# Throwaway matmuls, a paired first gather and half chunks in a mixer and mixture-of-experts block

## The edit

After the turns of the first x columns TensorE does eight more throwaway matmuls. ScalarE copies the first four strided column chunks of x to contiguous tiles (into the buffers of the hidden values), and the first quad's gathers of these chunks read the copies. The first eight chunks are gathered, evicted (now all by VectorE) and used in pairs, with one chunk of a pair gathered ahead. In the last step down matmuls of the third and fourth hidden chunks wait for their own half of a weight chunk, and the third one of the next group goes ahead of the combination. The last add of the dense part is released per token block, one reduction replaces two adds in the final norm, and the output is scaled and stored in six parts, not four.

```diff
...
     selG = temp(TB * P).rearrange("p (m n) -> p m n", m=TB)
     selWT = temp(T)
     hidden, hT4 = (temp(512) for _ in range(2))
+    x_first = [v.rearrange("q (m c p) -> q m c p", m=TB, c=2) for v in (hT4, hidden)]
     outJ = at(B_X + TEMPS - 2048, 2048).rearrange("p (m d) -> p m d", m=TB)
 
 
...
     s_e, s_hS = sem("silu_ready"), sem("hidden_ready")
     s_ht, s_hT = sem("hidden_turned"), sem("hiddenT_ready")
     s_yn = sem("y_bank_done")
+    s_last0, s_xc = sem("last_piece_first_rows_done"), sem("first_chunks_copied")
+    s_half = [sem(f"last_chunk{n}_half_landed") for n in range(4)]
     s_yd, s_ya = sem("y_by_dve"), sem("y_by_act")
     s_comb, s_add = sem("combined"), sem("added")
     s_fss, s_xg = sem("final_squares"), sem("times_final_gain")
...
                     for c in range(2):
                         src = w_down_q[bass.ds(q, 1), :, :, 2 + c, e * 512:(e + 1) * 512].rearrange(
                             "q p e n -> p (q e) n")
-                        sp.dma_start(slot[:, :, c, :], src).then_inc(landed[s], 16)
+                        sp.dma_start(slot[:, :, c, :], src).then_inc(s_half[e] if c == 0 else landed[s], 16)
 
         load_quad(0)
         sp.wait_ge(s_steps, 3)
...
         with sp.Fori(1, last) as it:
             load_quad(it)
         load_quad(last, final=True)
-        for m in range(TB):
+        for n, (m, c0, width) in enumerate(((0, 0, 512), (0, 512, 512), (1, 0, 1024))):
             for k in range(2):
-                sp.wait_ge(s_out[k], m + 1)
-                cols = slice(k * 1024, (k + 1) * 1024)
+                sp.wait_ge(s_out[k], n + 1)
+                cols = slice(k * 1024 + c0, k * 1024 + c0 + width)
                 sp.dma_start(out_rows[:, m, cols], outS[:, m, cols]).then_inc(s_store, 16)
-        sp.wait_ge(s_store, 16 * 2 * TB)
+        sp.wait_ge(s_store, 16 * 6)
 
     @block.gpsimd
     def _(pool):
...
                                       src[:, m, c * P:(c + 1) * P], ident)
             mm.then_inc(s_turned, 1)
 
-        def piece(i, c, kc, banks, start, stop):
+        def piece(i, c, kc, banks, start, stop, first_half=None):
 
             pe.wait_ge(s_wl, i * PT + (c + 1))
             b = c % AHEAD
...
                 pe.matmul(o, xH[:, kc, cols], wH[b], start=start, stop=False)
                 pe.matmul(o, xL[:, kc, cols], wH[b], start=False, stop=False)
                 mm = pe.matmul(o, xH[:, kc, cols], wL[b], start=False, stop=stop)
+                if m == 0 and first_half is not None:
+                    mm.then_inc(first_half, 1)
             mm.then_inc(s_pu, 1)
 
 
...
             turn_rows(x0, j, 4 + j % 4)
 
         turn_x(0)
+        for _ in range(8):
+            pe.matmul(ps[:, 7, 0:P], ident, ident, start=True, stop=True)
         pe.wait_ge(s_gtT, 1)
 
         for c in range(PT):
...
                     piece(12, c, c // 2, (bank, bank + 2), c < 2, c >= PT - 2)
                 else:
                     bank = 4 + c // KC
-                    piece(13, c, c % KC, (bank, bank + 2), c % KC == 0, c % KC == KC - 1)
+                    piece(13, c, c % KC, (bank, bank + 2), c % KC == 0, c % KC == KC - 1,
+                          s_last0 if c == PT - 1 else None)
 
         for m in range(TB):
             pe.wait_ge(s_x2, 7 + m)
...
         def step(it, final=False):
 
 
-            def gather(b, ks=range(4)):
+            def gather(b, ks=range(4), signal=True, ahead=False):
                 for k in ks:
                     bank = 3 if b == 0 and k < 2 else 4 + b
+                    if not ahead and b == 1 and k >= 2:
+                        bank = 6
                     for m in range(TB):
-                        mm = pe.matmul(ps[:, bank, k * P:(k + 1) * P], x_chunks[:, m, 4 * b + k, :], selG[:, m, :],
+                        rows = x_chunks[:, m, 4 * b + k, :]
+                        if not ahead and b == 0:
+                            rows = x_first[k // 2][:, m, k % 2, :]
+                        mm = pe.matmul(ps[:, bank, k * P:(k + 1) * P], rows, selG[:, m, :],
                                        start=(m == 0), stop=(m == 1), skip_group_check=True)
-                if ks.stop != 2 or b == 0:
+                if signal:
                     mm.then_inc(s_gath, 1)
 
             def combine(k):
...
                 pe.wait_ge(s_sel, 1)
                 pe.wait_ge(s_yd, 1)
                 pe.wait_ge(s_ya, 1)
+                pe.wait_ge(s_xc, 1)
                 gather(0, range(0, 2))
-                keep_busy(8)
+                pe.wait_ge(s_xc, 2)
+                gather(0, range(2, 3), signal=False)
+                keep_busy(4)
 
             for i in range(4):
 
                 half, up = i // 2, i % 2
-                if i == 0:
-                    pe.wait_ge(s_xd, 3 * it + 1)
+                if isinstance(it, int):
+                    if i == 0:
+                        pe.wait_ge(s_xd, 1)
+                    elif i == 2:
+                        pe.wait_ge(s_xd, 5)
+                elif i == 0:
+                    pe.wait_ge(s_xd, 3 * it + 3)
                 elif i == 2:
-                    pe.wait_ge(s_xd, 3 * it + 3)
+                    pe.wait_ge(s_xd, 3 * it + 5)
                 if isinstance(it, int) and i == 0:
                     mlanded(pe, it, 0)
                 else:
                     for e in range(QUAD):
                         mlanded(pe, it, 4 * i + e)
                 for c in range(8):
-                    if isinstance(it, int) and i == 0 and c == 2:
-                        gather(0, range(2, 4))
-                        gather(1, range(0, 2))
-                    if i == 0 and c == 2:
-                        pe.wait_ge(s_xd, 3 * it + 2)
-                    if isinstance(it, int) and i == 0 and c == 4:
-                        gather(1, range(2, 4))
-                    if c == 4 and up == 0:
-                        pe.wait_ge(s_xa, 2 * it + (half + 1))
+                    if isinstance(it, int) and i == 0:
+                        if c == 2:
+                            gather(0, range(3, 4))
+                            gather(1, range(0, 1), signal=False)
+                            pe.wait_ge(s_xd, 2)
+                        if c == 4:
+                            gather(1, range(1, 2))
+                            gather(1, range(2, 3), signal=False)
+                            pe.wait_ge(s_xd, 3)
+                        if c == 6:
+                            gather(1, range(3, 4))
+                            pe.wait_ge(s_xd, 4)
+                    if not isinstance(it, int) and i == 0 and c == 2:
+                        pe.wait_ge(s_xd, 3 * it + 4)
+                    if c == 4 and i == 0 and not isinstance(it, int):
+                        pe.wait_ge(s_xa, 2 * it)
+                    if c == 4 and i == 2:
+                        pe.wait_ge(s_xa, 2 * it + 1)
                     if isinstance(it, int) and i == 0 and c in (2, 4, 6):
                         mlanded(pe, it, c // 2)
                     kc = 8 * half + c
...
                 pe.wait_ge(s_yd, 2 * it + 1)
                 pe.wait_ge(s_ya, 2 * it + 1)
                 pe.wait_ge(s_add, 8 * it + 4)
-                gather(0, range(0, 2))
-                gather(0, range(2, 4))
+                gather(0, range(0, 2), ahead=True)
+                gather(0, range(2, 4), ahead=True)
                 for b in range(1, 4):
-                    gather(b)
+                    gather(b, ahead=True)
             pe.wait_ge(s_hT, it + 1)
             pe.wait_ge(s_sw, it + 1)
             if not final:
-                pe.wait_ge(s_xd, 3 * it + 6)
-                pe.wait_ge(s_xa, 2 * it + 4)
+                pe.wait_ge(s_xd, 3 * it + 8)
+                pe.wait_ge(s_xa, 2 * it + 3)
 
             def down(c, n):
 
...
                     combine(k)
                 return
 
+            pe.wait_ge(s_half[0], 16)
+            down(2, 0)
             for n in range(4):
-                mlanded(pe, it, 20 + n, more=1)
-                down(2, n)
+                mlanded(pe, it, 20 + n)
                 down(3, n)
+                if n < 3:
+                    pe.wait_ge(s_half[n + 1], 16)
+                    down(2, n + 1)
                 combine(2 * n)
                 combine(2 * n + 1)
 
...
                     dve.wait_ge(s_x2t, j + 1)
                     dve.tensor_copy(x2T[:, 2 * j:2 * j + 2, :].rearrange("p c t -> p (c t)"),
                                     ps[:, bank, :]).then_inc(s_2d, 1)
+        dve.wait_ge(s_last0, 1)
+        add_out(1, 1, 0)
         dve.wait_ge(s_pu, G_D + 2 * PT + AHEAD)
-        for m in range(TB):
-            add_out(1, 1, m)
+        add_out(1, 1, 1)
         dve.wait_ge(s_x2t, 7)
         dve.tensor_copy(x2T[:, 12:14, :].rearrange("p c t -> p (c t)"), ps[:, 2, :]).then_inc(s_2d, 1)
         dve.wait_ge(s_acc, 3)
...
                     if m == 1:
                         link(ins)
                 dve.wait_ge(s_rs, H + 2)
```

(32 more changed lines are left out.)

## What the kernel has to compute

```python
h = rmsnorm(x, mix_norm_g[l])
proj = h @ w_in[l]
...
merged = (jax.nn.sigmoid(g_sb) * (o_sb @ w_branch_sb[l])
          + jax.nn.sigmoid(g_da) * (o_da @ w_branch_diff[l]))
x = x + merged @ w_out[l]
h2 = rmsnorm(x, ffn_norm_g[l])
x = x + hierarchical_moe(h2, ...)
... # tokens sorted by expert into blocks xblk of expert e
(jax.nn.silu(xblk @ w_gate[e]) * (xblk @ w_up[e])) @ w_down[e]
...
...
return rmsnorm(x, final_norm_g)
```

## The kernel as it stood

| | before |
|---|---|
| median of 3 runs (range) | 1621.22 us (1619.38 to 1622.51) |
| the profiled execution: its own time, its span | 1622.48 us, 1620.6 us |
| PE busy, share of the span | 1282.8 us, 79% |
| DVE, ACT busy | 540.0 us, 416.6 us |
| DMA traffic, mean | 529.14 MB, 327 GB/s |
| chain that ended last: PE, DMA, DVE, SPq | 58%, 37%, 2%, 1% |

### Profiler output for the unedited kernel

How to read it: one execution, slowest core, us unless ns; L and a number is a source line. 1 busy time by engine, 2 the same in 40 slices (tenths; PEclk the granted TensorE clock), 3 DMA queues, 4 the chain that set the end, 5 groups by cost and what they waited for, 6 DMA issues and landing times.

```text
span 1620.6 us, 18545 instructions
## 1 busy us (share of the span) xinstructions
PE 1282.8 (79%) x7038; PEld 818.5 (51%) x7038; DVE 540.0 (33%) x1024; ACT 416.6 (26%) x800; POOL 37.2 (2%) x62
## 2 busy tenths in 40 slices
PE   8999999999999999999747647647648648558445
PEld 7888888887887888856214214114114115124111
DVE  5655558766767666421200200200200201101003
ACT  4544445656566555411000000000000000000001
POOL 2000001010000000000000000000000000000001
PEclk9999999999999999999978878869778879879778
DMA  9655545444434656799999999999999999999996
GB/s 334 226 193 207 190 173 208 156 156 147 149 138 150 246 188 233 295 374 431 431 430 432 429 432 432 430 432 432 430 432 432 429 433 432 430 433 431 430 428 247
DMA packets 77340, 529.14 MB, mean 327 GB/s; under 512 B 4624, under 2 KB 5344, under 8 KB 53616
## 3 DMA queue, kind: packets, MB, share of 16 engines
q1 hardware_dynamic: 76528, 524.88, 79.2%
q0 software_dynamic: 768, 3.65, 0.6%
HBM read 526.42 MB, written 2.10 MB: 326 GB/s over the span
## 4 chain that ended last, share of the span: by engine, by line
PE 58%; DMA 37%; DVE 2%; SPq 1%; issue 1%; ACT 1%; DVEq 0%; ACTq 0%
DMA arena<-in_w_up 21%; PE ps L571 13%; PE ps L573 12%; DMA arena<-in_w_down 12%; PE ps L572 12%; PE ps L903 9%; PE ps L943 5%; DMA arena<-in_w_gate 3%; SPq L476 1%; PE ps L855 1%; PE ps L867 1%; PE ps L561 0%; PE ps L834 0%; DVE split L1015 0%; PE ps L777 0%
## 5 line engine op out<-in xcount | busy, mean ns | idle before, releaser
L903 PE MATMUL ps<-arena,late 128*32 128x512 f32 x1776 | 276.6, 705 | 154.1 <-DMA arena<-in_w_up 152.8
L1015 DVE TENSOR_TENSOR split<-arena,split 128x512 fp32r<-128x512 f32 x448 | 307.1, 694 | 227.3 <-ACT split L1522 225.0
L571 PE MATMUL ps<-split 128*128 128x512 f32 x896 | 359.4, 401 | 4.8 <-DVE split L1015 2.7
L573 PE MATMUL ps<-split 128*128 128x512 f32 x896 | 351.2, 392 | 0.0
L572 PE MATMUL ps<-split 128*128 128x512 f32 x896 | 350.8, 392 | 0.0
L1522 ACT CAST split<-arena 128x512 fp32r<-128x512 f32 x448 | 274.7, 622 | 269.1 <-PE ps L573 268.2
L903 PE MATMUL ps<-late 128*32 128x512 f32 x264 | 133.0, 677 | 93.0 <-DMA arena<-in_w_gate 93.0
L903 PEld LDWEIGHTS ps<-arena,late 128*32 128x32 f32 x1776 | 70.5, 127 | 262.8 <-issue 173.7
L571 PEld LDWEIGHTS ps<-split 128*128 128x128 f32 x896 | 169.3, 189 | 39.4 <-issue 4.1
L573 PEld LDWEIGHTS ps<-split 128*128 128x128 f32 x896 | 169.2, 189 | 36.8
L572 PEld LDWEIGHTS ps<-split 128*128 128x128 f32 x896 | 169.5, 189 | 32.6
(11 more groups left out here) (259 smaller groups left out, 644.0 us busy)
## 6 DMA issues: line engine op xcount, KB each, us to landing
arena<-in_w_up SPq DMA_DIRECT2D x61, 2048.0 KB, 20.0
arena<-in_w_down SPq DMA_DIRECT2D x52, 2048.0 KB, 23.3
arena<-in_w_gate SPq DMA_DIRECT2D x48, 2048.0 KB, 21.3
arena<-in_w_in SPq DMA_DIRECT2D x39, 2048.0 KB, 7.5
late<-in_w_gate SPq DMA_DIRECT2D x15, 2048.0 KB, 13.0
arena<-in_w_out SPq DMA_DIRECT2D x8, 2048.0 KB, 7.7
late<-in_w_down SPq DMA_DIRECT2D x8, 2048.0 KB, 15.1
arena<-in_w_branch_sb SPq DMA_DIRECT2D x4, 2048.0 KB, 7.8
```

Source lines behind the costliest of these rows:

```text
L571: pe.matmul(o, xH[:, kc, cols], wH[b], start=start, stop=False)
L573: mm = pe.matmul(o, xH[:, kc, cols], wL[b], start=False, stop=stop)
L903: mm = pe.matmul(ps[SLOTS * e:SLOTS * e + SLOTS, up, :], xgT[:, kc, SLOTS * e:SLOTS * e + SLOTS], expert_words(it, i, e, c), start=(kc == ...
L1015: dve.tensor_tensor(wL[b], piece_of_ring(c), wH[b].bitcast(F32), ALU.subtract).then_inc(s_wl, 1)
```

## Forecast, written ahead of the run

Four places, each on a different limit: TensorE bounds the dense stage, DMA at 431 GB/s paces from 750 us. Sum 2.4 + 4.0 + 0.6 + 1.5 + 0.4 = 8.9 us, so 1612.5 us, range 1608.5 to 1617.5 us.

## Timing with the edit

Run time stayed within half a per cent, down by 0.48%.

| | before | after |
|---|---|---|
| median of 5 runs (range) | 1620.91 us (1618.66 to 1622.51) | 1613.27 us (1612.28 to 1614.24) |
| the profiled execution: its own time, its span | 1622.48 us, 1620.6 us | 1614.09 us, 1612.3 us |

The ratio of the runs is 0.9952, with a 95% interval of 0.9941 to 0.9963: the kernel became 7.8 us faster (6.0 to 9.6 us). The two traced executions differ by 8.3 us.

What follows compares the result with a forecast made beforehand.

Steps and rivals of the forecast that it cites:

- the first quad: Expert stage's first quad: ring slots free about 1 to 5 us earlier, DMA shortage of 4.9 us cut by 4.0 us.
- the last step: Kernel's end: half-chunk down matmuls under the previous copy save 0.8 us twice, say 1.5 us; finer output 0.4 us.
- the slower kernel: Start and end: throwaways stay 0.24 us each, overrun by 1.2 us; DMA shortage stays, stores cost 1 us; 1624 us, chance 0.02.
- the start: Before the first split piece: eight throwaway matmuls fill TensorE's 2.68 us idle gap; full clock saves 2.4 us, carried onward.
- the split add: Before the router: splitting the add-out is worth about 0.6 us.

## Afterwards

### Why the prediction was right

The kernel takes 1613.27 us where 1612.5 was forecast, and each part of the sum can be checked by itself. Two figures of the forecast don't follow from its own terms: 1621.2 less 8.9 us is 1612.3, not 1612.5 us, and the slower kernel, with 1.2 and 1 us more, would have taken 1623.4, not 1624 us.

**The main cause.** Three gains of like size add up, each measured in a kernel that has it alone: the first quad's gathers in pairs from contiguous rows (0.9984 of the time before, 2.6 us), the throwaway matmuls at the start (0.9986, 2.3 us) and the last step by half chunks with finer output (0.9982, 2.9 us). The three sum to 7.8 us, which is what the whole change gives (0.9952); each has an interval of about 1.6 us either way, so that the sum agrees so well is luck, the more so as a fourth gain, the split add's 0.6 us, is in none of the three. The traces divide the 8.30 us into 2.85 us at the start, 0.58 us at the split add, 3.63 us in the first quad and 2.06 us in the last step and the output, less 0.74 us lost before the last step's first combination and 0.08 us in two other stretches. The largest is the first quad: from the first gather to the landing of the up weights 36.8 us instead of 40.4, as DMA moves 413 GB/s there instead of 348.

**The start, forecast at 2.4 us.** The step was that matmuls in TensorE's 2.68 us idle gap keep it at full clock for the first two pieces, and that the dense stage carries the gain on. With them alone the fourth group of transposes of x came at 17.59 us instead of 20.21. Right: 2.6 us (2.9 in the full change, where the first piece also began 0.3 us earlier), and none was lost on the way. The size depends on the execution one compares with: of five traces without these matmuls three have that group at 19.9 to 20.2 us and two at 19.0 to 19.1, and against those two the gain is 1.4 to 1.7 us. The Trainium skill, "TensorE: Matmul & The Clock Gate", section "What's actually happening", has the low clock as the default state, which activity releases; the traces agree, with 0.43 us a matmul behind the gap and 0.23 us where it is filled.

**The first quad, forecast at 4.0 us.** The step was that ring slots come free 1 to 5 us earlier and 4 of the 4.9 us that DMA is short are won back. The mechanism is right: counted from the first gather, the first late up load was issued 5.7 us earlier and the last one 4.3 us. The size was 3.6 us, and 3.4 us with this part alone, where TensorE was 4.3 us ahead, so each microsecond on TensorE was worth about 0.8 at the landing. The forecast was 0.4 us too high here and, against the same pair of traces, 0.5 us too low at the start; that the two cancel is luck.

Its parts can be read from the time between the first gather and the landing of the up weights. Without any of this change it was 40.4 to 40.7 us where TensorE fell to half clock behind its wait for ScalarE. It was 38.7 us with twelve throwaway matmuls in that wait, and 39.0 us in a trace that kept full clock there without them: full clock is worth 1.4 to 1.9 us. With the chunks gathered and used in pairs, still from strided rows, it was 38.2 us, 0.5 to 0.8 us less; this holds the four throwaway matmuls fewer behind the first gather, 0.44 us of TensorE's time. With contiguous rows as well it was 36.8 to 37.0 us, 1.2 to 1.5 us less. The forecast had contiguous rows at 0.11 us an instruction; they took 0.13 us (1.60 us for twelve, 2.87 us strided).

One line shows the weight loads of all gathers of the changed kernel (ns min/median/max of one; only the first quad's first chunks are contiguous):

```profile
L868 PEld LDWEIGHTS ps<-arena x512: 186/311/315, 697.5 to 1463.0; 128*128 128x128 f32 x171
```

With strided gathers the least is 291 ns. The strided rows step by 16 float32 words. The Trainium skill, "SBUF — State Buffer", section "Door 1: The DMA port swizzle", says that reads which cross to a new 16-byte line with each element pay a penalty, and puts the free stride at 4 float32 words; the 186 against 311 ns agree.

**The split add, forecast at 0.6 us.** The step was that VectorE adds the first token block while TensorE does the second one's last products. From the last dense matmul to the first gather it took 11.12 us instead of 11.70, in both traced kernels that have it. Right.

**The last step, forecast at 1.5 + 0.4 us.** The step was that a group's third-chunk down matmuls run under the copy of the group before, which brings two of the last three groups 0.8 us nearer, and that finer output gives 0.4 us. From the first combination to the last add 15.42 us instead of 16.87, 1.45 us; from there to the end 0.6 us. Inside, the second group came 0.83 us nearer to the first, the third 0.07 us (VectorE's squares of 1.2 us stand before its copy, as forecast), the fourth 0.55 us and not the 0.8 us that the forecast had twice, since ScalarE's square of the column group before stands ahead of its copy. The timeline of the changed kernel shows that pair, below the throwaway matmuls of the start:

```profile
6.45 1.95 PE L602 MATMUL ps<-cst 128*128 128x128 f32 x16
...
1598.16 0.63 ACT L1793 ACTIVATE late<-late 128x512 f32<-128x512 f32 x1 [3.76 <-DVE late L1514]
...
1598.79 0.57 ACT L1795 COPY late<-ps 128x512 f32<-128x512 f32 x1
```

**What the sum left out.** In the traced execution of the changed kernel 0.7 us are lost between the last step's down start and the first combination (12.14 us against 11.40). After a wait for DMA of 8 to 9 us TensorE restarts at half clock; that lasted about 5.1 us in the changed kernel (to 1579.7 us, from 1574.64) and 3.7 us before (to 1585.3, from 1581.62), and half of the 1.4 us between them is the 0.7 us. The matmuls of that stretch are the same in both kernels. With the last step's change alone it took 10.93 us, with the whole change but strided gathers 12.09 us, and in the five traces without the new order 10.9 to 11.7 us. So the new order does not need to cost this; whether it or the rest of the change makes the longer half clock likelier, three traces can't say. Without the 0.7 us the trace's gain would be 9.0 us, near the forecast's 8.9.

**The rival that did not come.** A slower kernel needed throwaway matmuls that stay at half rate and run past the first piece. They began at 6.45 us and took 1.95 us for sixteen, 0.12 us each, and were done 0.9 us before it.

### What to carry to other kernels

Cut two traces at the same few events and subtract stretch by stretch: here eight stretches gave the whole 8.3 us, and the stretch that DMA paces took 840.2 to 840.4 us in six of seven traces, so that whatever moved its start moved the end. Where a stage lives on DMA at its full rate, look for the missing transfers at its head, and for the engine that frees buffers too late; a wait there costs again by the clock behind it. A serial tail of compute, copy and combine gets shorter when the next group's independent part runs under the copy, until the copying engines' other work (squares, here) is what stands before the copy.

### What the runs showed of the hardware

The clock behind a short idle time differs between executions, though the instructions there are the same. In the dense stage TensorE has one long wait, near 500 us, 1.9 us for ScalarE. Busy time by window around it, first of the kernel before, then of the kernel with the throwaway matmuls alone (the granted clock is the third figure from the end):

```profile
500.00:505.00 5.00, 3.07 (x11) 2.13 (x10) 3.46 (x11) 4.14 (x9) 0.00 (x0) 0.83 0.53 218
505.00:510.00 5.00, 5.00 (x19) 4.03 (x19) 3.57 (x10) 3.37 (x6) 0.00 (x0) 0.83 0.00 0
```

```profile
500.00:505.00 5.00, 4.65 (x20) 3.87 (x21) 3.95 (x12) 4.82 (x10) 0.00 (x0) 1.00 0.02 7
505.00:510.00 5.00, 5.00 (x24) 4.11 (x23) 4.02 (x7) 3.29 (x6) 0.00 (x0) 1.00 0.29 47
```

A mean of 0.83 is a stretch partly at 1.2 and partly at 2.4 GHz. Of eight traces three (before, after, the first quad alone) have the fall there and 669.0 to 669.1 us of dense stage; five don't and have 667.4 to 667.5. No part of the change acts there. The same happens at the first quad's wait (12.33 or 10.63 us for the same 96 matmuls), at the first pieces (the fourth group of transposes at 19.9 to 20.2 us or at 19.0 to 19.1 without the eight throwaway matmuls) and, once, in the forty throwaway matmuls of the router (6.26 or 4.37 us). Each is worth 1 to 2 us, so together they could account for most of the 2 to 5 us between the fastest and the slowest run of a kernel; that they do was not tested. The Trainium skill, "TensorE: Matmul & The Clock Gate", section "What's actually happening", says that the number of slow matmuls at a start varies from run to run of one kernel; the traces agree, with these pairs of numbers. Throwaway matmuls in such a gap may therefore buy certainty as much as time: with them the fourth group of transposes was at 17.4 to 17.6 us in all three traces.

DMA's rate in the expert stage is 431 GB/s in both kernels over 790 us. The Trainium skill, "DMA: Bandwidth & Descriptors", section "Where 436 GB/s comes from", has 435.2 GB/s as the ceiling of the ports into the on-chip memory, and the trace stays just below it.
